# Four places for the row tiles of x, a count for each head's state, and a layernorm subtraction on GpSimd in a hybrid decoder layer

**Profile.** One profiled execution on the slowest core, in us unless ns is written; L12 is line 12 of the kernel. 1 busy time (PEld: TensorE's weight loads), 2 busy tenths in 40 slices (PEclk: granted clock), 3 DMA queues, 4 the chain that ended last, 5 costly groups with the idle time before them and its releaser, 6 DMA issues.

```text
span 1503.1 us, 23198 instructions; the slowest of 8 cores (1451.8 to 1503.1 us)
## 1 busy us (share of the span) xinstructions
PE 1370.7 (91%) x7376; PEld 654.9 (44%) x7376; DVE 750.1 (50%) x1362; ACT 802.5 (53%) x1365; POOL 80.9 (5%) x156
## 2 busy tenths in 40 slices
PE   5979989969999999979999998997999999989996
PEld 3323446424433445534433344553443334447456
DVE  6634446526475455726265445562735434456234
ACT  3446575414356775704347677570435767676225
POOL 0000000000000000000000000000000000000000
PEclk9878899989999999999999999999999999999998
DMA  8806658988783766897792276699879106656981
GB/s 154 140 14 106 109 95 145 196 167 155 142 178 85 141 112 113 184 176 139 161 159 81 57 141 112 113 199 168 138 160 176 57 29 114 122 101 125 161 159 63
DMA packets 42596, 193.37 MB, mean 129 GB/s; under 512 B 4976, under 2 KB 7280, under 8 KB 25072
## 3 DMA queue, kind: packets, MB, share of 16 engines
q0 software_dynamic: 21888, 153.10, 59.2%
q1 hardware_dynamic: 20160, 38.35, 8.2%
q10 hardware_dynamic: 432, 0.43, 0.2%
HBM read 329.49 MB, written 15.47 MB: 230 GB/s over the span
## 4 chain that ended last, share of the span: by engine, by line
PE 67%; ACT 10%; DMA 8%; DVE 8%; issue 6%; DVEq 0%; ACTq 0%; SPq 0%; POOLq 0%
PE psb L444 43%; DMA xin<-x 6%; PE psb L656 4%; PE psb L697 4%; PE psb L606 3%; PE psb L467 3%; PE psb L610 2%; ACT Sbf L910 1%; ACT AR L1014 1%; DVE Sst L1180 1%; PE psb L619 1%; PE psb L634 1%; DMA AR<-x 1%; PE psb L529 1%; DMA ws<-wstream 1%
## 5 line engine op out<-in xcount | busy, mean ns | idle before, releaser
L444 PE MATMUL psb<-AR,ws 128*128 128x512 bf16 (+1 forms) x2432 | 478.1, 351 | 38.0 <-DVE R L1454 30.7
L444 PE MATMUL psb<-Rb,ws 128*128 128x512 bf16 x2096 | 485.2, 386 | 19.7 <-ACT TMP L856 10.9
L444 PEld LDWEIGHTS psb<-AR,ws 128*128 128x128 bf16 x2432 | 238.1, 99 | 258.8 <-issue 73.7
L444 PEld LDWEIGHTS psb<-Rb,ws 128*128 128x128 bf16 x2096 | 204.7, 99 | 274.9 <-issue 68.0
L1043 ACT ACTIVATE TMP<-psb 128x512 f32<-128x512 f32 x128 | 73.8, 602 | 237.3 <-PE psb L444 219.3
L1014 ACT ACTIVATE AR<-psb 128x1024 bf16<-128x1024 f32 (+1 forms) x144 | 139.3, 974 | 67.4 <-PE psb L610 65.8
L1473 POOL DMA_DIRECT2D ws<-wstream x152 | 80.7, 531 | 1379.0 <-PE psb L444 1233.4
L1435 DVE TENSOR_TENSOR AR<-TMP 128x512 bf16<-128x512 f32 x128 | 86.0, 688 | 76.6 <-ACT TMP L1043 76.5
L940 ACT ACTIVATE AR<-R 128x256 bf16<-128x256 f32 (+1 forms) x104 | 48.0, 461 | 120.3 <-DVE R L1262 65.1
L656 PE MATMUL psb<-AR,V 128*128 128x512 bf16 (+3 forms) x320 | 86.2, 357 | 18.6 <-DVE AR L1379 9.0
L606 PE MATMUL psb<-AR,KT 128*128 128x512 bf16 (+3 forms) x320 | 84.3, 354 | 3.8 <-DVE TMP L1368 3.8
(11 more groups left out here) (156 smaller groups left out, 1481.8 us busy)
## 6 DMA issues: line engine op xcount, KB each, us to landing
ws<-wstream POOLq DMA_DIRECT2D x136, 1024.0 KB, 10.2
ws<-wstream POOLq DMA_DIRECT2D x8, 768.0 KB, 10.2
xin<-x SPq DMA_DIRECT2D x12, 512.0 KB, 22.6
AR<-x_features SPq DMA_DIRECT2D x12, 512.0 KB, 25.2
h_spill<-AR SPq DMA_DIRECT2D x24, 256.0 KB, 25.0
out<-TMP SPq DMA_DIRECT2D x24, 256.0 KB, 2.5
R<-h_spill SPq DMA_DIRECT2D x24, 256.0 KB, 3.5
ws<-wstream POOLq DMA_DIRECT2D x8, 512.0 KB, 9.8
```

What stands on the lines that cost most here:

```text
L444: ins = e.matmul(T[key][0:m, 0:cols.stop - cols.start], wv[:, kc, col0:col0 + m], rhs[kc][:, cols], start=(kc == 0), stop=(kc == n - 1))
```

**Old kernel.**

- three runs: median 1497.72 us (1496.87 to 1592.61)
- the profiled execution: 1504.89 us, span of its slowest core (core 3) 1503.1 us
- spans of cores 0 to 7: 1471.0, 1453.0, 1491.4, 1503.1, 1451.8, 1471.6, 1493.9, 1475.7 us
- granted TensorE clock of cores 0 to 7: 0.986, 0.989, 0.966, 0.963, 0.990, 0.984, 0.979, 0.981
- TensorE busy, core 3: 1370.7 us (91%)
- VectorE busy: 750.1 us (50%)
- ScalarE busy: 802.5 us (53%)
- GpSimd busy: 80.9 us (5%), all of it issues of weight transfers
- weight queue, share of the 16 DMA engines: 59.2%

**Task.**

```python
def layer_norm(x, g, b):
    mu = jnp.mean(x, axis=-1, keepdims=True)
    var = jnp.mean(jnp.square(x - mu), axis=-1, keepdims=True)
    return (x - mu) * lax.rsqrt(var + LN_EPS) * g + b

def reference(x, positions, ...):
    cos, sin = rope_tables(positions)
    h = layer_norm(x, ln_in_g, ln_in_b)
    mix = token_mixer(h, cos, sin, ...)      # GLA + MLA, gates, output projection
    h = layer_norm(DEEPNORM_ALPHA * h + mix, ln1_g, ln1_b)
    ff = jnp.square(jax.nn.relu(h @ w_ff1)) @ w_ff2
    return layer_norm(DEEPNORM_ALPHA * h + ff, ln2_g, ln2_b)

# the state of GLA, chunk by chunk
state = exp(b_last) * state + einsum('bhjd,bhjv->bhdv', ki * exp(b_last - b), vi)
```

**Patch.**

- Tiles 2 and 3 of x get places of their own in the part of V that only the last group fills. All four transfers start once the group's output projection is done, and the transposed x follows behind them. In the last group the copies into V wait until the statistics are taken. The statistics of the four tiles are taken at hidden tiles 9, 11, 13 and 15 of the first half, where before two were taken at tiles 9 and 13 and two between the residual sums.
- The state of the even head gets a semaphore of its own, so that ScalarE copies it before VectorE has updated the odd head, and TensorE waits for each head by itself.
- ScalarE squares the GLA output before it copies the states of a pair's last chunk; for the second pair two gate exponentials go ahead as well.
- Two of the gate and branch tiles of the PSUM plan change their ring of banks.
- In layernorm 1 of each group and in layernorm 2 of the last group GpSimd subtracts the mean, between the issues of weight blocks; VectorE only scales.

```diff
@@ plan_psum
-            T.ring((kind, g, c), 'A' if kind == 'mg' else 'H', A if kind == 'mg' else H)
+            in_a = kind == 'mg' or c >= 6
+            T.ring((kind, g, c), 'A' if in_a else 'H', A if in_a else H)
@@ x_tile
-            return XIN[:, 2 * (tt % 2):2 * (tt % 2) + 2, :].rearrange("p a b -> p (a b)") if g else XA[:, tt, :]
+            if g == 0:
+                return XA[:, tt, :]
+            if tt < 2:
+                return XIN[:, 2 * tt:2 * tt + 2, :].rearrange("p a b -> p (a b)")
+            return V[:, 8 + 2 * tt:10 + 2 * tt, :].rearrange("p a b -> p (a b)").bitcast(F32)
@@ pe_program, GLA chunks
-                        if tt:
-                            pe.wait_ge(state_bf, 16 * g + 8 * pair + 2 * tt)
-                        elif g:
-                            pe.wait_ge(state_bf, 16 * (g - 1) + 8 * pair + 8)
                         vs = 12 + 2 * tt + pair
                         for h in heads:
+                            if tt:
+                                pe.wait_ge(state_bf, 16 * g + 8 * pair + 2 * tt - 1 + h % 2)
+                            elif g:
+                                pe.wait_ge(state_bf, 16 * (g - 1) + 8 * pair + 7 + h % 2)
@@ act_program
+            def gla_states(g, pair, tt):
+                for hl in range(2):
+                    h = 2 * pair + hl
+                    if hl:
+                        act.wait_ge(*T.done('kv', g, pair, tt))
+                    else:
+                        act.wait_ge(state_even, 8 * g + 4 * pair + tt + 1)
+                    e.activation(Sbf[:, h, :], Sst[:, h, :], AF.Identity, scale=TMP[:, 4 + h, tt * P + P - 1:tt * P + P]).then_inc(state_bf, 1)
@@ gla_chunks
-                    act.wait_ge(*T.done('kv', g, pair, tt))
-                    for hl in range(2):
-                        h = 2 * pair + hl
-                        e.activation(Sbf[:, h, :], Sst[:, h, :], AF.Identity, scale=TMP[:, 4 + h, tt * P + P - 1:tt * P + P]).then_inc(state_bf, 1)
+                    if tt < 3:
+                        gla_states(g, pair, tt)
@@ main loop of act_program
+                if g == NG - 1:
+                    act.wait_ge(x_var, 4 * NG)
                 for tt in range(4):
                     copy_out(V[:, g * 4 + tt, 0:512], ('v', g, tt, 0))
...
                 gla_chunks(g, 0)
+                gla_states(g, 0, 3)
                 gla_rstd(g, 0)
                 gla_rstd(g, 1)
                 gla_prepare(g, 1)
                 gla_chunks(g, 1)
-                gla_gate(g, 0)
+                act.wait_ge(e_kept, g + 1)
+                for c in range(2):
+                    gate_exp('gg', g, c, gate_slot(c), c)
+                gla_states(g, 1, 3)
                 gla_rstd(g, 2)
                 gla_rstd(g, 3)
-                for c in range(1, 8):
+                for c in range(2):
+                    act.wait_ge(*T.done('gg', g, c))
+                    sigmoid_tail(gate_slot(c), g_gate)
+                for c in range(2, 8):
                     gla_gate(g, c)
@@ dve_program, chunk_state
-                    if hl:
-                        ins.then_inc(T.empties(*key), 1)
+                    ins.then_inc(T.empties(*key) if hl else state_even, 1)
@@ dve_program, norm_by_halves
                 ln_moments(g, w, 0)
-                n = ln_centre(g, w, 0, 0)
                 residual(1, 2)
                 for c in range(8):
-                    n2 = ln_centre(g, w, 0, c + 1) if c < 7 else n
-                    ln_scale(g, w, 0, c, n)
-                    n = n2
+                    ln_scale(g, w, 0, c)
                     if c < 5:
                         residual(1, c + 3)
                 ln_moments(g, w, 1)
-                n = ln_centre(g, w, 1, 0)
                 for c in range(8):
-                    n2 = ln_centre(g, w, 1, c + 1) if c < 7 else n
-                    ln_scale(g, w, 1, c, n)
-                    n = n2
+                    ln_scale(g, w, 1, c)
@@ dve_program, MLP
-                        if hf == 0 and j in (9, 13) and g + 1 < NG:
-                            x_stats(g + 1, j // 4 - 2)
+                        if hf == 0 and j in (9, 11, 13, 15) and g + 1 < NG:
+                            x_stats(g + 1, (j - 9) // 2)
...
-                            if c in (3, 5) and g + 1 < NG:
-                                x_stats(g + 1, (c + 1) // 2)
@@ pool_program
+            def ln_centre(g, w, a):
+                cols = parts(g, w)[a]
+                pool.wait_ge(*T.done('lnsum', g, w, a))
+                for c in range(8):
+                    pool.wait_ge(*(T.done('wo', g, c, a) if w == 1 else T.done('f2', g, 1, c, a)))
+                    pool.wait_ge(*T.full('lnsq', g, w, a))
+                    e.tensor_tensor(R32[:, c, cols], R32[:, c, cols], LNM[:, cols], ALU.subtract).then_inc(ln_centred, 1)
...
                     e.dma_start(out=WS[i % NSLOT][:, 0:kc * n], in_=ws_d[:, off:off + kc * n]).then_inc(w_in[i % NSLOT], 16)
+                    if name in ('FF1_1', 'FF1_3'):
+                        ln_centre(i // NB, 1, 0 if name == 'FF1_1' else 1)
+            for a in range(2):
+                ln_centre(NG - 1, 2, a)
@@ sp_program, fetch_x
                         sp.wait_ge(*T.full('wo', g - 1, 7, 1))
-                        if tt >= 2:
-                            sp.wait_ge(x_var, 4 * g + tt - 1)
+                        sp.wait_ge(x_var, 4 * g)
                     e.dma_start(out=x_tile(g, tt), in_=x_d[g * TG + tt * P:g * TG + (tt + 1) * P, :]).then_inc(x_in[tt], 16)
-                    if g and tt == 1:
-                        for q in range(4):
-                            e.dma_start(out=XF[:, 2 * q:2 * q + 2, :], ...).then_inc(xt_in, 16)
+                for q in range(4 if g else 0):
+                    e.dma_start(out=XF[:, 2 * q:2 * q + 2, :], ...).then_inc(xt_in, 16)
```

More of the change, by code:

```diff
@@ L360, in build_program @@
         e_kept = sem("group_decay_kept")
-        state_bf = sem("state_bf16_ready")
+        state_bf, state_even = sem("state_bf16_ready"), sem("state_of_even_head_ready")
         g_rstd, r_sig = sem("gla_rstd_ready"), sem("r_sigmoid_ready")
@@ L364, in build_program @@
         ln_var, ln_rstd, ln_x, ln_out = sem("ln_var"), sem("ln_rstd"), sem("ln_x"), sem("ln_out")
+        ln_centred = sem("ln_centred")
         ff_h = sem("ff_hidden_ready")
@@ L389, in h_count, with centred_count @@
             return g * 24 + w * 8 + a * 8 + c + 1
+        def centred_count(g, w, a, c):
+            return 16 * g + 8 * a + c + 1 + (16 if w == 2 else 0)
         def ln_x_count(g, w, a, c):
@@ L852, in sigmoid_tail, with gate_exp, gate @@
                 e.activation(t, t, AF.Exp, scale=-1.0).then_inc(ready, 1)
-            def gate(kind, g, c, t, col, ready):
+            def gate_exp(kind, g, c, t, col):
                 act.wait_ge(*T.full(kind, g, c))
                 e.activation(t, T[(kind, g, c)], AF.Exp, bias=NBG[:, col:col + 1], scale=-1.0).then_inc(T.empties(kind, g, c), 1)
+            def gate(kind, g, c, t, col, ready):
+                gate_exp(kind, g, c, t, col)
                 act.wait_ge(*T.done(kind, g, c))
@@ L1201, in ln_moments @@
                     dve.wait_ge(ln_rstd, k - a)
+                if w == 2:
+                    dve.wait_ge(ln_centred, centred_count(g, 1, 1, 7))
                     dve.wait_ge(out_ready, 8 * g)
@@ L1211, in ln_moments, with ln_scale @@
                 e.scalar_tensor_tensor(LNR[:, cols], T[squares][:, 0:n_], 1.0 / D, TMP[:, 0, cols], ALU.mult, ALU.subtract).then_inc(T.empties(*squares), 1)
[L1213 to L1219, removed]
+            def ln_scale(g, w, a, c):
                 cols = parts(g, w)[a]
                 dve.wait_ge(ln_rstd, LN_PASSES.index((g, w, a)) + 1)
-                dve.wait_step(centred)
+                dve.wait_ge(ln_centred, centred_count(g, w, a, c))
                 e.tensor_tensor(R32[:, c, cols], R32[:, c, cols], LNR[:, cols], ALU.mult).then_inc(ln_x, 1)
@@ L1355, in dve_program @@
                     copy_out(KT[:, h, t0:t0 + TG], ('kt', g, h))
+                if g == NG - 1:
+                    dve.wait_ge(x_var, 4 * NG)
                 for tt in range(4):
@@ L1482, in fetch_x @@
                         sp.wait_ge(*T.full('wo', g - 1, 7, 1))
-                        if tt >= 2:
-                            sp.wait_ge(x_var, 4 * g + tt - 1)
+                        sp.wait_ge(x_var, 4 * g)
                     e.dma_start(out=x_tile(g, tt), in_=x_d[g * TG + tt * P:g * TG + (tt + 1) * P, :]).then_inc(x_in[tt], 16)
-                    if g and tt == 1:
-                        for q in range(4):
-                            e.dma_start(out=XF[:, 2 * q:2 * q + 2, :], in_=xt_d[2 * q * P:(2 * q + 2) * P, g * TG:(g + 1) * TG].rearrange("(a p) t -> p a t", p=P)).then_inc(xt_in, 16)
+                for q in range(4 if g else 0):
```

(1 more changed line is left out.)

**Predicted.** TensorE, busy for 91% of the span, was taken as the bound, so only its waits on the slowest core could pay. 1497.7 - 22 - 7 - 4 - 3 = 1462 us, between 1445 and 1484.

**Effect.** Faster: a run takes 0.83% less time than it did.

Over 13 runs each the changed kernel took 1484.88 us in the median, the kernel before 1503.11 us. The ratio is 0.9917 (95% interval 0.9892 to 0.9942): faster by 0.8%, within the bound of 2%, and 0.9 us above the range that was given. The ratio is formed from the fast runs alone, since some executions of either kernel were slow ones, with a lower granted clock on the cores of a die, and they pull the median of 1503.11 us up. The profiled execution took 1485.34 us, its slowest core, core 6, 1483.5 us.

The account below looks back on a forecast made before the run.

Parts of the forecast that it names:

- layernorm term: In the layernorms, moving VectorE's 415 ns subtraction to GpSimd wins some 3 us in all, or maybe nothing.
- strongest way to the other side: As feed-forward begins, queued x delays weights or the fourth tile, and GpSimd's subtraction delays layernorm and weight issues; near 1504 us.
- x term: At the feed-forward residual, four places let x's tiles start together, removing 22 of core 3's 30.7 us wait.
- GLA term: State handover: a count per head saves about 7 of 11.2 us; earlier squares and gate exponentials save 4 of 10.9.
- argument from the fast core: Core 1, at nearly full clock, shows a core without the long wait; the other three gains lower its 1453 us.

**Why the prediction was wrong.**

The prediction took 22 us for the four places of x, 11 us for the GLA changes and 3 us for the layernorm subtraction off the 1497.7 us before, and came to 1462 us with a range from 1445 to 1484 us. Measured were 1484.9 us, a ratio of 0.9917 to the kernel before.

**The main cause.** GpSimd's eight subtractions for the layernorm's first half stand in its queue in front of the issue of the third weight block of the MLP's first matrix. They took 6.56 us, and held that block back by about 5 us. Meanwhile the DMA lay idle (share 0.01 over 7 us on core 6, the slowest). The block then went out together with the four tiles of x and the transposed x, at the start of the stage in which the DMA is full (share 1.02 over 56 us on core 6), so the transfer that stands last in x's queue landed late. With these subtractions the last piece of the transposed x landed 84.8 to 88.6 us after the end of the output projection, with all subtraction on VectorE at 73.6 to 79.5 us. VectorE needs it between the squares of the MLP's second half, and the product with the second half's second weight matrix, which waits for these squares, took 40.8 to 41.4 us in three groups instead of 30.2 us.

With the subtraction put back on VectorE alone the kernel took 1456.0 us, 29 us less, and that stage gave back 24.2 of them. With only the first half's subtraction put back and the second half's left on GpSimd it took 1452.9 us, so it is the first half's that cost. With all subtractions left on GpSimd but the block issued before them, VectorE's wait for the transposed x was gone, though the kernel still took 1471.5 us, as its output projection grew by 22 us. With two tiles of x fetched in the attention stage that wait was gone as well, at 1455.6 us.

**The step that failed: the layernorm term, +3 us forecast, 29 us lost.** The prediction's sum counted only the pace of the subtraction and put at nothing, without a reason, what the subtractions do to the weight issues that stand behind them in GpSimd's queue. GpSimd's busy share of 5% does not show that order. The prediction did name late weight issues and a slow subtraction, as its strongest way to the other side (1504 us), but it looked for the price in late weights, a late fourth tile or a slow layernorm, and not in the transposed x. The weights hardly pay. TensorE waited 1.7 us for them on core 6 (0.5 us before); the transposed x, which shares the DMA with them, pays: VectorE waited 34.4 us for it, where it waited for none of it before.

**Its smaller part was mis-sized as well.** GpSimd was put at 600 to 700 ns a chunk, which no run shows, and took 846 ns. VectorE's scaling of 416 ns rose to 629 ns in the mean. The first hidden half became 4.1 us longer over the four groups where a gain was forecast.

**The x term was too small, not too large.** 22 us were forecast. With the x part alone undone the changed kernel took 1518.2 us, so that part is worth 33 us beside GpSimd's subtraction. The x and GLA parts together, with the subtraction on VectorE, brought 48 us (ratio 0.9681) where 33 were forecast. My own first reading of the two traces, that the wait had merely moved from the third tile to the transposed x and that the x part brought nothing, fell with that run. In part the wait did move, because the transposed x now goes out behind all four tiles: even with the subtraction on VectorE, VectorE waited 13.4 us for it and TensorE 6.6 us for the squares.

**The GLA term was right in its sum, not in its parts.** 11 us were forecast; with that part alone undone the kernel was 9.4 us slower. The wait for the states went from 11.2 us to 0.2 us or nothing. The waits for the gate exponentials (10.9 us before, 12.7 us after) did not fall; the stage of the second gates became shorter by 3.0 us a group all the same, and 4.5 us in all were lost in the stage of the first pair (7 us against the kernel with the GLA part undone).

**The argument from the fast core was half right.** Core 1 before (1453.0 us) had no long wait, and the prediction let the other gains come on top. Its distance from core 3, 50 us, was not all wait: 18.9 us of it were there when the first group reached the MLP, where core 3's granted clock lay between 0.76 and 0.86 from 20 to 200 us. The best cores after took 1456.0 and 1460.3 us, since core 0 too has 12 us more in the second half's second matrix than the kernel before. With VectorE subtracting, the cores took 1436.9 to 1452.7 us.

**What stays open.** How the 29 us divide is not settled to the end. Holding back the block alone, with the subtraction on VectorE and GpSimd otherwise idle, cost 8.6 us. In the mean over the eight cores and three groups it moved the last piece of the transposed x from 69.8 to 78.8 us, most of the way to the 82.0 us of the changed kernel. VectorE waits only for what lands after it is needed, so the last 3 us can cost more than the first 9; how much they cost, no run shows. In that run the block went out just after x's first two tiles instead of between them, and that is the visible difference on the slowest cores (second tile at 7.2 us against 14.7 us, last piece at 80 us against 85 us, second group). A run with exactly the changed kernel's order of issues and nothing else was not made. Giving GpSimd the same work on unused data cost 20.6 us, but in the output projection and the first hidden half, where VectorE had become slower, so it does not settle this either.

The Trainium skill, "DMA: Bandwidth & Descriptors", section "Queues, rings and completion order", states that each DMA engine takes turns between the queues that have work for it, a packet at a time. The trace agrees in kind: a tile of x that was issued beside a weight block landed within 0.3 us of it (13.8 and 13.6 us, 21.7 and 21.5 us after the end of the output projection, on core 6 in the third group), on another queue and half its size.

**What to carry to other kernels.**

An engine that issues transfers is not free because it is 5% busy: look at what stands in its queue behind the work that you give it, and put the work behind an issue that others depend on, not in front of it. Where the DMA was full here, the late weight block was paid for by another transfer with a near deadline, on another queue; look for the wait there, and move bytes out of the full stage before anything else. If a change has several parts, price each by the wait that it may create elsewhere, not only by the one that it removes.

**What the runs showed of the hardware.**

VectorE slowed down beside GpSimd. Worked out from the changed kernel's trace (core 6): of the 80 scalings of 128 by 256 in float32, both inputs in SBUF, the 53 that overlapped with a subtraction of GpSimd took 738 ns in the mean, the other 27 took 415 ns. With the subtraction on VectorE all 80 took 419 ns. The Trainium skill, "GPSIMD Engine Reference", section "Key points", says that GpSimd shares its SBUF interfaces with VectorE and contends with instructions that have two SBUF inputs; the trace agrees. VectorE's residual sums, with one input in PSUM, stayed at 418 ns in the same kernel.

The cores of a pair finish apart. In the profiled execution of the changed kernel one core of each pair of neighbours is 19 to 23 us behind, and the later one is not always the same in other runs (core 1 in one, core 0 in the next). With the DMA relieved (subtraction on VectorE, two tiles fetched early, or GpSimd subtracting in the second half only), the spans of all eight cores lie within 16, 14 and 6 us of one another. What gives one core of a pair the advantage was not tried.

In the second group of the changed kernel (core 6) TensorE's granted clock was 1.00, the upper of its levels (2.4 GHz), over 56 us of steady work, and averaged 0.82 over the next 28 us, in which it stalled for the transposed x, so for part of them it was at the lower level (1.2 GHz).
